# Recurrent layer of a two-layer decoder trunk: two reorderings and a square moved between engines

## Chip, cores and metric

The kernel runs on one core of one Trainium2 chip. The metric is the device time of one execution in microseconds, the median of several runs. The engines are named as the profile names them: PE is TensorE's matmul, PEld its weight load, DVE is VectorE, ACT is ScalarE, POOL is GpSimd, and SP is SyncE, which here issues most of the DMAs. Each engine works through its own list of instructions in order, and the lists are tied to each other by semaphores alone.

## What is computed

The program is a trunk of two layers for 2048 tokens of width 1024: gated linear attention, a mixture of experts, a recurrent layer (Griffin's RG-LRU), a second mixture of experts, and a final norm. Only the recurrent layer is touched. Cut to what matters, it is:

```
h  = rmsnorm(x, norm_w)
xb, gb = split(h @ w_in)                      # two branches, 1024 channels each
gate = gelu_tanh(gb)
xc = conv_b + sum over 4 taps of xp[:, tap:tap+seq] * conv_w[tap]
r  = sigmoid(xc @ w_rgate + b_rgate)          # block by block of 256 channels
i  = sigmoid(xc @ w_igate + b_igate)
log_a = -8 * r * softplus(-lam)
a  = exp(log_a)
mult = sqrt(-expm1(2 * log_a))
hs = scan over tokens of  a * state + xc * i * mult
y  = hs * gate ;  output  y @ w_out
```

The kernel writes the term under the root as a product: with s = tanh(8 * r * softplus(-lam)), the value -expm1(2 log_a) equals s * (1 + a*a), and s is kept above 2^-116 so that the root has a positive argument.

## The kernel before

The recurrent layer is the function `lru`. It runs 16 steps: four groups of 512 tokens, and in each group four blocks of 256 channels. A tile of [128, 2, 512] holds a block's channels on 128 partitions, twice, for 512 tokens. Products in fp32 are made of three matmuls each (`matmul3`, lines 118 to 120): a tile is split into a high part, copied on ACT, and a low part, the difference, made on DVE. So each weight tile (`wx` for the convolved branch, `wg` for the gate, `wr` for the two gates of the recurrence) and each operand passes both ACT and DVE (`split`, lines 1777 and 1878).

While step n works on its group of tokens, it also prepares one tile of 128 rows of the next group: tile t = n + 4, for t below 16, so in steps 0 to 11. DVE adds up the row tile one step earlier (`combine`, lines 1885 and 1886), ACT takes its mean square and root, DVE normalises it to `h` (`normalise`, line 1892), PE transposes it into the two PSUM banks XB (`transpose`, line 1998), and `take_hT` brings it from there into the split tiles `hT_hi` (ACT, line 1794) and `hT_lo` (DVE, line 1899). Those tiles lie partly in a lent buffer, so the profile shows the same instructions under the name `carry_split` in half of the groups.

In the order of PE, step n is: the gate's branch (48 matmuls; here W), the transposes (8; T), the products for the recurrence gates (24; R), and the convolved branch of step n+1 (48; X). W waits for `gate_done` of step n-1, T for `h` and for `take_xb`, R for the low part of `xc`, X for `hT_lo` and for the low part of its weights.

On ACT, step n is: `take_xb`, mean square and root of tile t, the high part of `wx`, `take_xc`, `take_gate` (a table load and the gelu), `take_hT`, the high part of `wg`, `decays` (a table load, four sigmoids, two tanh, a table load, two exp), the high part of `wr`, and `root` (a table load and the square root). `take_gate` overwrites the tile `gate` that the recurrence of step n-1 still reads, so it waits for `y_done`:

```
def take_gate(n):
    after(act, gb_ps_done, n)
    after(act, y_done, n - 1)
    nc.scalar.activation(gate[:], ps[:, GB:GB + 2], ACT.Gelu_apprx_tanh).then_inc(gate_done, 1)
```

On DVE, step n is: `convolve` (released by `take_xb`), `normalise`, the low part of `xc`, `recur` of step n-1 (line 1946 to 1953: a product with the root, two scans, a copy, and the product with the gate that gives `y`), the low part of `wx`, `take_hT`, the low part of `wg`, `gated_input`, `combine`, `ratio` (lines 1938 to 1940), and the low part of `wr`. The steps are thus a pipeline in which the recurrence lags one step.

SP stores `y` of step n-1 after `y_done`, and after it issues the loads of the weights of step n+2, each behind the `lo_done` of the tile that it overwrites.

Of the kernel before, what the change touches and what calls it, by code (L numbers as in the profile page):

```python
# [1630 lines left out]
def lru(nc, k, x_dram, y_rows, early, carry, out_early, w_out, w_in, conv_w, conv_b, w_r, b_r, w_i, b_i, lam, yT_dram):  # L1631
# [3 lines left out]
    with ExitStack() as ctx:  # L1635
# [43 lines left out]
        xc_hi_done, xc_lo_done = m.plain("xc_hi_done"), m.plain("xc_lo_done")  # L1679
        gb_ps_done, gate_done = m.plain("gb_ps_done"), m.plain("gate_done")  # L1680
        rg_ps_done, rg_done, decay_done = m.plain("rg_ps_done"), m.plain("rg_done"), m.plain("decay_done")
        ratio_done, mult_done, y_done = m.plain("ratio_done"), m.plain("mult_done"), m.plain("y_done")
        y_stored = m.plain("y_stored")
        order = m.plain("vector_order")
        block = m.block()
# [4 lines left out]
        def after(eng, sem, i):  # L1690

            if i >= 0:
                eng.wait_ge(sem, i + 1)

        def after_dma(eng, sem, i):
            if i >= 0:
                eng.wait_ge(sem, (i + 1) * DMA)
# [75 lines left out]
        @block.scalar  # L1773
        def _(act):
            def split(kind, n):
                after_dma(act, kind["landed"], 2 * n + 1 if kind is wr else n)
                nc.scalar.activation(kind["hi"][:], kind["raw"][:], ACT.Copy).then_inc(kind["hi_done"], 1)

            def mean_square(t):
                after(act, x_done, t)  # L1780
                after(act, std_done, t - 1)
                nc.scalar.activation(square[:], x[:, t % 2], ACT.Square, accum_out=ss[:]).then_inc(ss_done, 1)

            def root_mean(t):
                after(act, h_done, t - 1)
                after(act, ss_done, t)
                nc.scalar.activation(std[:], ss[:], ACT.Sqrt, bias=k.eps[:, 0:1], scale=1.0 / D)\
                    .then_inc(std_done, 1)

            def take_hT(t, bank):  # L1790
                after(act, hT_ps_done, t)
                buf, cols = tile_columns(t)
                for b in range(2):
                    nc.scalar.activation(hT_hi[buf][:, 4 * b:4 * b + 4, cols],
                                         ps[:, bank + b].rearrange("p (a c) -> p a c", c=P),
                                         ACT.Copy).then_inc(hT_hi_done, 1)

            def take_xb(n):
                after(act, xb_ps_done, n)
                after(act, conv_done, n - 1)  # L1800
                nc.scalar.activation(xb[:, :, TAPS - 1:], ps[:, XB:XB + 2], ACT.Copy).then_inc(xb_done, 1)

            def take_xc(n):
                after(act, conv_done, n)
                after(act, rg_ps_done, n - 1)
                nc.scalar.activation(xc_hi[:], xc[:], ACT.Copy).then_inc(xc_hi_done, 1)
# [6 lines that stand above are left out]
            def decays(n):  # L1813
                at = (n % LRU_BLOCKS) * LCT
                after(act, rg_ps_done, n)
                after(act, y_done, n - 1)
                for c in range(LCT):
                    nc.scalar.activation(a[:, c], ps[:, RG + c], ACT.Sigmoid, bias=par[:, at + c, BR:BR + 1])
                    last = nc.scalar.activation(inp[:, c], ps[:, IG + c], ACT.Sigmoid, bias=par[:, at + c, BI:BI + 1])
                last.then_inc(rg_done, 1)  # L1820
                after(act, rg_done, n)
                for c in range(LCT):
                    last = nc.scalar.activation(s_[:, c], a[:, c], ACT.Tanh, scale=par[:, at + c, SP:SP + 1])
                last.then_inc(decay_done, 1)
                after(act, decay_done, 2 * n)
                for c in range(LCT):
                    last = nc.scalar.activation(a[:, c], a[:, c], ACT.Exp, scale=par[:, at + c, MSP:MSP + 1])
                last.then_inc(decay_done, 1)

            def root(n):  # L1830
                after(act, ratio_done, n)
                nc.scalar.activation(s_[:], s_[:], ACT.Sqrt).then_inc(mult_done, 1)

            mean_square(0)
            root_mean(0)
            for t in range(GT):
                take_hT(t, 2 * (t % 2))
                if t + 1 < GT:
                    mean_square(t + 1)
                    root_mean(t + 1)  # L1840
                if t:
                    split(kinds[t - 1], 0)
            act.wait_ge(par_in, (TAPS + 4) * DMA)
            nc.scalar.activation(soft[:], par[:, :, SP], ACT.Abs).then_inc(soft_done, 1)
            act.wait_ge(soft_done, 1)
            nc.scalar.activation(soft[:], soft[:], ACT.Exp, scale=-1.0).then_inc(soft_done, 1)
            act.wait_ge(soft_done, 2)
            nc.scalar.activation(soft[:], soft[:], ACT.Ln, bias=1.0).then_inc(soft_done, 1)
            for n in range(STEPS):
                t = n + GT  # L1850
                take_xb(n)
                if t < NT:
                    mean_square(t)
                    root_mean(t)
                if n + 1 < STEPS:
                    split(wx, n + 1)
                take_xc(n)
                take_gate(n)
                if t < NT:
                    take_hT(t, XB)  # L1860
                if n + 1 < STEPS:
                    split(wg, n + 1)
                decays(n)
                if n + 1 < STEPS:
                    split(wr, n + 1)
                root(n)

        @block.vector
        def _(dve):
# [25 lines left out]
            def take_hT(t, bank):  # L1895
                buf, cols = tile_columns(t)
                for b in range(2):
                    after(dve, hT_hi_done, 2 * t + b)
                    last = nc.vector.tensor_tensor(
                        hT_lo[buf][:, 4 * b:4 * b + 4, cols], ps[:, bank + b].rearrange("p (a c) -> p a c", c=P),  # L1900
                        hT_hi[buf][:, 4 * b:4 * b + 4, cols].bitcast(F32), ALU.subtract)
                last.then_inc(hT_lo_done, 1)
# [28 lines left out]
            def gated_input(n):  # L1931
                after(dve, rg_done, n)
                step.add(nc.vector.tensor_tensor(inp[:], inp[:], xc[:], ALU.mult))

            def ratio(n):
                after(dve, decay_done, 2 * n + 1)
                after_dma(dve, y_stored, n - 1)
                step(nc.vector.tensor_tensor(y[:], a[:], a[:], ALU.mult))
                step(nc.vector.tensor_scalar(y[:], y[:], 1.0, None, ALU.add))
                nc.vector.scalar_tensor_tensor(out=s_[:], in0=s_[:], scalar=2.0 ** -116, in1=y[:],  # L1940
                                               op0=ALU.max, op1=ALU.mult).then_inc(ratio_done, 1)

            def recur(n):
                at = (n % LRU_BLOCKS) * LCT
                after(dve, mult_done, n)
                step(nc.vector.tensor_tensor(inp[:], inp[:], s_[:], ALU.mult))
                for c in range(LCT):
                    step.add(nc.vector.tensor_tensor_scan(inp[:, c], a[:, c], inp[:, c],
                                                          last_h[:, at + c:at + c + 1], ALU.mult, ALU.add))
                after(dve, gate_done, n)  # L1950
                step.wait()
                step.add(nc.vector.tensor_copy(last_h[:, at:at + LCT].unsqueeze(2), inp[:, :, GROUP - 1:]))
                nc.vector.tensor_tensor(y[:], inp[:], gate[:], ALU.mult).then_inc(y_done, 1)
                step.wait()
# [16 lines left out]
            for n in range(STEPS):  # L1971
                t = n + GT
                convolve(n)
                if t < NT:
                    normalise(t)
                take_xc(n)
                if n:
                    recur(n - 1)
                if n + 1 < STEPS:
                    split(wx, n + 1)  # L1980
                if t < NT:
                    take_hT(t, XB)
                if n + 1 < STEPS:
                    split(wg, n + 1)
                gated_input(n)
                if t + 1 < NT:
                    combine(t + 1)
                ratio(n)
                if n + 1 < STEPS:
                    split(wr, n + 1)  # L1990
# [186 lines left out]
```

## Time and profile before

| | us |
|---|---|
| median of 3 runs | 3014.01 (3011.21 to 3019.95) |
| the profiled execution, its own time | 3014.33 |
| span from its first to its last instruction | 3012.6 |
| mean granted clock of PE over the span | 0.945 |
| busy over the span: PE, PEld, DVE, ACT, POOL | 2619.9, 2100.4, 1820.9, 1647.7, 590.5 |

The recurrent layer lies between about 1601 and 2130 us of the span. Its first `take_xb` starts at 1629.39 us and the last write of `y` ends at 2125.5 us. A timeline row gives an instruction's start and duration, the engine, the line, what it writes and reads, and, in brackets, how long its engine had been idle before it and which instruction ended that. Matmuls overlap, so their durations add up to more than the time they take.

### The profile page before, as it was taken

Reading aid. Unit: us, or ns where it says so; the run is one execution under the profiler, and the core shown is the slowest. Engines: PE = TensorE matmul, PEld = TensorE weight load, DVE = VectorE, ACT = ScalarE, POOL = GpSimd, SP = SyncE. Lnnn points to the kernel's source line nnn. Section 1 sums busy time; section 2 is a strip of 40 time slices with the busy share of each in tenths; the row PEclk is TensorE's granted clock in tenths of the full one; section 3 lists DMA queues with packets and bytes.
Section 4 is the critical chain, followed back from the end, with each engine's and each line's share of the span. In section 5 each row is a group of like instructions: output and inputs, shape, how many; then the busy total and the mean of one; then the engine's idle time right before and its main releaser. Section 6 shows DMA issues by size and latency. Waiting matters only on the chain. (4 is left out here: it accounts for less than half of the span.)

```text
span 3012.6 us, 41660 instructions
## 1 busy us (share of the span) xinstructions
PE 2619.9 (87%) x12246; PEld 2100.4 (70%) x12246; DVE 1820.9 (60%) x3169; ACT 1647.7 (55%) x2260; POOL 590.5 (20%) x795
## 2 busy tenths in 40 slices
PE   6999999999799599999976999999599589999850
PEld 4878878788688477777755777777488467777640
DVE  4555555554456566565636888877465577556546
ACT  5565565554344366565635666675444376555532
POOL 0000000000011344555430000000011255545420
PEclk9999999999899799999987999999799799999985
DMA  3223223331445589789866545451444599877867
GB/s 122 90 91 101 89 91 105 104 107 57 142 155 167 173 295 312 273 281 323 271 218 215 175 166 168 144 171 63 128 154 147 178 350 337 289 264 265 307 237 293
DMA packets 388258, 573.61 MB, mean 190 GB/s; under 512 B 33408, under 2 KB 304000, under 8 KB 384000
## 3 DMA queue, kind: packets, MB, share of 16 engines
q1 hardware_dynamic: 353104, 457.23, 45.8%
q0 software_dynamic: 32688, 105.99, 9.4%
q10 hardware_dynamic: 2304, 8.39, 0.7%
q8 instruction: 81, 1.33, 0.2%
q14 instruction: 81, 0.66, 0.1%
HBM read 449.32 MB, written 122.22 MB: 190 GB/s over the span
## 5 line engine op out<-in xcount | busy, mean ns | idle before, releaser
L1445 DVE TENSOR_TENSOR experts_gu_lo<-carry_raw,experts_gu_hi 128x1024 fp32r<-128x1024 f32 x256 | 296.6, 1220 | 64.4 <-ACT experts_gu_hi L1404 62.4
L1327 POOL DMA_INDIRECT experts_rows<-h_rows,experts_source_now x194 | 269.8, 1391 | 274.0 <-PE experts_ps L1497 129.3
L118 PE MATMUL experts_ps<-experts_gu_hi,experts_hT_hi 128*128 128x512 f32 x760 | 316.3, 416 | 3.0 <-issue 3.0
L119 PE MATMUL experts_ps<-experts_gu_lo,experts_hT_hi 128*128 128x512 f32 x760 | 300.3, 395 | 0.0
L120 PE MATMUL experts_ps<-experts_gu_hi,experts_hT_lo 128*128 128x512 f32 x760 | 299.9, 395 | 0.0
L1404 ACT ACTIVATE experts_gu_hi<-carry_raw 128x1024 fp32r<-128x1024 f32 x256 | 250.2, 1057 | 52.5 <-DMA carry_raw<-in_moe_w_up 42.8
L1456 DVE TENSOR_TENSOR experts_hT_lo<-experts_ps,experts_hT_hi 128x512 fp32r<-128x512 f32 x194 | 133.2, 687 | 240.6 <-ACT experts_hT_hi L1383 233.6
L963 POOL MEMSET route_empty<- 128x512 int32 x2 | 1.1, 564 | 1322.1 <-POOLq L160 1322.1
L118 PE MATMUL route_ps<-route_w_hi,route_src_hi 128*128 128x512 f32 x512 | 208.6, 407 | 45.7 <-DVE route_src_lo L1029 45.7
L1396 ACT ACTIVATE experts_y<-experts_ps,experts_by_block 128x1024 f32<-128x1024 f32 x99 | 110.6, 1117 | 213.8 <-DMA y_rows<-experts_y,experts_target_now 208.4
L119 PE MATMUL route_ps<-route_w_lo,route_src_hi 128*128 128x512 f32 x512 | 203.4, 397 | 0.0
L120 PE MATMUL route_ps<-route_w_hi,route_src_lo 128*128 128x512 f32 x512 | 203.1, 397 | 0.0
L1497 PE MATMUL experts_ps<-ident,experts_rows 128*128 128x128 f32 x776 | 121.1, 279 | 93.4 <-DMA experts_rows<-h_rows,experts_source_now 90.7
L118 PE MATMUL experts_ps<-experts_wd_hi,experts_aT_hi 128*128 (+1 forms) x396 | 172.1, 435 | 26.8 <-DVE experts_aT_lo L1461 22.7
L1497 PEld LDWEIGHTS experts_ps<-ident,experts_rows 128*128 128x128 f32 x776 | 92.8, 142 | 136.1 <-issue 109.9
L120 PEld LDWEIGHTS experts_ps<-experts_gu_hi,experts_hT_lo 128*128 128x128 f32 x760 | 142.6, 188 | 34.6
L118 PEld LDWEIGHTS experts_ps<-experts_gu_hi,experts_hT_hi 128*128 128x128 f32 x760 | 143.0, 188 | 29.6 <-issue 3.5
L119 PE MATMUL experts_ps<-experts_wd_lo,experts_aT_hi 128*128 (+1 forms) x396 | 161.9, 409 | 0.0
L119 PEld LDWEIGHTS experts_ps<-experts_gu_lo,experts_hT_hi 128*128 128x128 f32 x760 | 143.5, 189 | 25.7
L120 PE MATMUL experts_ps<-experts_wd_hi,experts_aT_lo 128*128 (+1 forms) x396 | 161.3, 407 | 0.0
L1451 DVE TENSOR_TENSOR experts_wd_lo<-ahead_wd_raw,experts_wd_hi 128x2048 fp32r<-128x2048 f32 x64 | 146.7, 2293 | 8.3 <-ACT experts_wd_hi L1410 7.0
L975 POOL DMA_INDIRECT expert_lists<-route_entry,route_place_int x64 | 61.7, 964 | 437.1 <-DVE route_place_int L1094 427.3
(322 smaller groups left out, 6757.1 us busy)
## 6 DMA issues: line engine op xcount, KB each, us to landing
carry_raw<-in_moe_w_gate SPq DMA_DIRECT2D x64, 1024.0 KB
carry_raw<-in_moe_w_up SPq DMA_DIRECT2D x64, 1024.0 KB
ahead_wd_raw<-in_moe_w_down SPq DMA_DIRECT2D x64, 1024.0 KB
gla_w_raw<-in_gla_w_in SPq DMA_DIRECT2D x32, 1024.0 KB, 7.3
ahead_wd_raw<-in_lru_w_in SPq DMA_DIRECT2D x32, 1024.0 KB
gla_w_raw<-in_gla_w_in SPq DMA_DIRECT2D x32, 512.0 KB, 5.1
route_src<-oT_rows SPq DMA_DIRECT2D x32, 512.0 KB
x_rows<-route_x_new SPq DMA_DIRECT2D x32, 512.0 KB, 2.9
```

The lines of the kernel that those rows point to most:

```text
L118: nc.tensor.matmul(out, w_hi, x_hi, start=first, stop=False)
L119: nc.tensor.matmul(out, w_hi, x_lo, start=False, stop=False)
L120: return nc.tensor.matmul(out, w_lo, x_hi, start=False, stop=last)
L963: pool.memset(empty[:, :, 1], 0)
L975: pool.indirect_dma_start(lists_out, bass.IndirectOffsetOnAxis(place_int[:, j, c:c + 1].bitcast(U32), 0), entry[:, j, c], None).then_inc(s ...
L1327: pool.indirect_dma_start(rows[:, b], None, h_halves[b], bass.IndirectOffsetOnAxis(source_now[b][:].bitcast(U32), 0))\
L1396: nc.scalar.activation(y[:].rearrange("p (b c) -> p b c", b=2), ps[:, Y:Y + 2], ACT.Copy, scale=by_block[:, bass.ds(i + (LAG - 2), 1), 1]. ...
L1404: nc.scalar.activation(gu_hi[:, slot(e), of_part(c)], gu_raw[:, slot(e), of_part(c)], ACT.Copy)\
L1445: nc.vector.tensor_tensor(gu_lo[:, slot(e), of_part(c)], gu_raw[:, slot(e), of_part(c)], gu_hi[:, slot(e), of_part(c)].bitcast(F32), ALU.s ...
L1451: nc.vector.tensor_tensor(wd_lo[:, slot(e)], wd_raw[:, slot(e)], wd_hi[:, slot(e)].bitcast(F32), ALU.subtract).then_inc(wd_lo_done, 1)
L1456: nc.vector.tensor_tensor(hT_lo[:, of_half(b)], ps[:, HT_ + b].rearrange("p (a c) -> p a c", c=P), hT_hi[:, of_half(b)].bitcast(F32), ALU. ...
L1497: last = nc.tensor.transpose(ps[:, HT_ + b, c * P:(c + 1) * P], rows[:, b, c * P:(c + 1) * P], k.ident[:])
```

## The change

Three things are moved or replaced, and no tile is added.

1. On ACT, `take_hT` comes ahead of `take_gate`. On DVE, the low part of `wx` and `take_hT` come ahead of `recur` of the step before.
2. The square of the decay, `a * a`, is made on ACT with the function Square, behind the exp, into the same tile `y`. The wait for the store of the former `y` moves to ACT with it.
3. `ratio` on DVE becomes one instruction, (y + 1) * s. The lower bound of s, which was fused into it, is a pass of its own (`guard`), which stands ahead of `combine`.

```diff
@@ scalar
                 last.then_inc(decay_done, 1)
+                after(act, decay_done, 2 * n + 1)
+                after_dma(act, y_stored, n - 1)
+                nc.scalar.activation(y[:], a[:], ACT.Square).then_inc(square_done, 1)
...
                 take_xc(n)
-                take_gate(n)
                 if t < NT:
                     take_hT(t, XB)
+                take_gate(n)
                 if n + 1 < STEPS:
                     split(wg, n + 1)
@@ vector
+            def guard(n):
+                after(dve, decay_done, 2 * n)
+                step.add(nc.vector.tensor_scalar(s_[:], s_[:], 2.0 ** -116, None, ALU.max))
+
             def ratio(n):
-                after(dve, decay_done, 2 * n + 1)
-                after_dma(dve, y_stored, n - 1)
-                step(nc.vector.tensor_tensor(y[:], a[:], a[:], ALU.mult))
-                step(nc.vector.tensor_scalar(y[:], y[:], 1.0, None, ALU.add))
-                nc.vector.scalar_tensor_tensor(out=s_[:], in0=s_[:], scalar=2.0 ** -116, in1=y[:],
-                                               op0=ALU.max, op1=ALU.mult).then_inc(ratio_done, 1)
+                after(dve, square_done, n)
+                step.wait()
+                nc.vector.scalar_tensor_tensor(out=s_[:], in0=y[:], scalar=1.0, in1=s_[:],
+                                               op0=ALU.add, op1=ALU.mult).then_inc(ratio_done, 1)
...
                 take_xc(n)
-                if n:
-                    recur(n - 1)
                 if n + 1 < STEPS:
                     split(wx, n + 1)
                 if t < NT:
                     take_hT(t, XB)
+                if n:
+                    recur(n - 1)
                 if n + 1 < STEPS:
                     split(wg, n + 1)
                 gated_input(n)
+                guard(n)
                 if t + 1 < NT:
                     combine(t + 1)
                 ratio(n)
```

## Rows read from the trace of the kernel before

**Rows 1.** The page: busy time, share and count of each engine.
```profile
PE 2619.9 (87%) x12246; PEld 2100.4 (70%) x12246; DVE 1820.9 (60%) x3169; ACT 1647.7 (55%) x2260; POOL 590.5 (20%) x795
```

**Rows 2.** Waits, 1658 to 2125 us: total, times, longest.
```profile
ACT L1811 <- DVE lru_y L1953: 97.4, 15, 6.5
...
PE lru_ps L118 <- DVE lru_hT_lo L1899: 12.7, 7, 2.3
...
PE lru_ps L118 <- DVE carry_split L1899: 5.5, 4, 2.1
...
PE lru_ps L118 <- DVE lru_wx_lo L1878: 3.3, 3, 1.3
```

**Rows 3.** Windows: steps 0 to 11, then 12 to 14; columns as headed.
```profile
core 0: us, PE busy (x) PEld busy (x) DVE busy (x) ACT busy (x) POOL busy (x), PEclk, DMA share, GB/s
...
1629.39:2001.89 372.50, 354.32 (x1543) 284.57 (x1542) 309.85 (x340) 255.72 (x290) 0.00 (x0) 0.99 0.46 154
2001.89:2092.04 90.15, 86.28 (x366) 68.16 (x366) 64.56 (x70) 56.53 (x58) 0.00 (x0) 1.00 0.38 129
```

**Rows 4.** Timeline of ACT, step 2.
```profile
1689.32 1.00 ACT L1801 ACTIVATE lru_xb<-lru_ps 128x1024 f32<-128x1024 f32 x1
...
1703.43 1.28 ACT L1811 ACT_TABLE_LOAD   x1 [6.54 <-DVE lru_y L1953]
...
1705.64 1.08 ACT L1794 ACTIVATE lru_hT_hi<-lru_ps 128x512 fp32r<-128x512 f32 x2
1706.59 1.92 ACT L1777 ACTIVATE lru_wg_hi<-ahead_wd_raw 128x2048 fp32r<-128x2048 f32 x1
...
1714.93 1.34 ACT L1827 ACTIVATE lru_a<-lru_a,lru_early_par 128x512 f32<-128x512 f32 x2
1716.18 1.04 ACT L1777 ACTIVATE lru_wr_hi<-lru_early_wr_raw 128x1024 fp32r<-128x1024 f32 x1
1717.24 1.28 ACT L1832 ACT_TABLE_LOAD   x1
1719.55 1.06 ACT L1832 ACTIVATE lru_s<-lru_s 128x1024 f32<-128x1024 f32 x1 [1.03 <-DVE lru_s L1940]
1720.52 1.01 ACT L1801 ACTIVATE lru_xb<-lru_ps 128x1024 f32<-128x1024 f32 x1
```

**Rows 5.** Timeline of DVE, step 2.
```profile
1695.90 1.29 DVE L1892 SCALAR_TENSOR_TENSOR lru_h<-lru_early_x,lru_rstd,lru_early_gain 128x1024 f32<-128x1024 f32 x1
...
1698.24 1.22 DVE L1946 TENSOR_TENSOR lru_inp<-lru_inp,lru_s 128x1024 f32<-128x1024 f32 x1
...
1702.13 1.22 DVE L1953 TENSOR_TENSOR lru_y<-lru_inp,lru_gate 128x1024 f32<-128x1024 f32 x1
1703.27 2.28 DVE L1878 TENSOR_TENSOR lru_wx_lo<-ahead_wd_raw,lru_wx_hi 128x2048 fp32r<-128x2048 f32 x1
1706.27 1.29 DVE L1899 TENSOR_TENSOR lru_hT_lo<-lru_ps,lru_hT_hi 128x512 fp32r<-128x512 f32 x2 [0.71 <-ACT lru_hT_hi L1794]
...
1716.30 1.23 DVE L1938 TENSOR_TENSOR lru_y<-lru_a 128x1024 f32<-128x1024 f32 x1 [0.40 <-ACT lru_a L1827]
1717.57 0.69 DVE L1939 TENSOR_SCALAR lru_y<-lru_y 128x1024 f32<-128x1024 f32 x1
1718.29 1.23 DVE L1940 SCALAR_TENSOR_TENSOR lru_s<-lru_s,lru_y 128x1024 f32<-128x1024 f32 x1
```

**Rows 6.** Timeline of PE, step 2: transposes, first X, first W of step 3.
```profile
1698.81 1.03 PE L1998 MATMUL lru_ps<-ident,lru_h 128*128 128x128 f32 x8
...
1707.61 0.50 PE L118 MATMUL lru_ps<-carry_split,lru_wx_hi 128*128 128x512 f32 x1 [2.25 <-DVE lru_hT_lo L1899]
...
1718.87 0.40 PE L118 MATMUL lru_ps<-carry_split,lru_wg_hi 128*128 128x512 f32 x1
```

**Rows 7.** Matmuls of X on hT_lo: ns of one, shortest, median, longest.
```profile
L119 PE MATMUL lru_ps<-lru_hT_lo,lru_wx_hi x128: 392/397/632, 1739.2 to 2089.0; 128*128 128x512 f32 x128
```

**Rows 8.** Timeline of ACT: mean square and root of step 0, root of step 15.
```profile
1630.31 1.05 ACT L1782 ACTIVATE lru_square<-lru_early_x 128x1024 bf16<-128x1024 f32 x1
...
1631.53 1.28 ACT L1787 ACT_TABLE_LOAD   x1
...
2119.31 1.06 ACT L1832 ACTIVATE lru_s<-lru_s 128x1024 f32<-128x1024 f32 x1 [1.98 <-DVE lru_s L1940]
```

More of the change, by code:

```diff
@@ L1681, in lru @@
         rg_ps_done, rg_done, decay_done = m.plain("rg_ps_done"), m.plain("rg_done"), m.plain("decay_done")
-        ratio_done, mult_done, y_done = m.plain("ratio_done"), m.plain("mult_done"), m.plain("y_done")
+        square_done, ratio_done = m.plain("square_done"), m.plain("ratio_done")
+        mult_done, y_done = m.plain("mult_done"), m.plain("y_done")
         y_stored = m.plain("y_stored")
```

## Prediction

> **What bounds the kernel now.** I read the page's busy shares first, then the waits of the recurrent layer, then its windows, and last the three engines' timelines of one step. The busy shares put PE first, at 87% [rows 1]. The waits seem to say what to do about it: in this layer PE stood 12.7 + 5.5 us for the low part of the transposed rows and 3.3 us for the low part of wx [rows 2], 21.5 us together. But the longest wait of all is ACT's: 97.4 us in 15 waits of up to 6.5 us at line 1811, the gate's table load, for y [rows 2]. The windows give the pace: steps 0 to 11 took 372.5 us, 31.0 us each, and steps 12 to 14 took 90.15 us, 30.05 us each [rows 3].
>
> So which wait ends last in a step? I follow step 2, with its take_xb at 1689.32 as zero [rows 4]. The next take_xb starts at 1720.52, that is at +31.20. The product X that it reads was finished before: PE's next instruction in order, the first matmul of W of step 3, had started at 1718.87 [rows 6], 1.65 us earlier. What take_xb was behind is root on its own engine, from 1719.55 for 1.06 us [rows 4]. So PE is not what sets the pace, although it waits. The ring that does goes through ACT and DVE:
>
> - take_xb at 0 releases the convolution on DVE; after it and the low part of xc, recur of step 1 starts at 1698.24, +8.92 [rows 5];
> - its last product, y, runs from 1702.13 for 1.22 us and ends at +14.03 [rows 5];
> - the gate's table load, which waited 6.54 us for it, starts at +14.11; take_hT follows at +16.32, the high part of wg at +17.27, and the exp ends at 1714.93 + 1.34, +26.95 [rows 4];
> - ratio's three DVE passes start at 1716.30 and end at 1718.29 + 1.23 = 1719.52, root starts at once at +30.23, and take_xb follows 0.97 us later, at +31.20 [rows 4, 5].
>
> Every link but the convolution's is either a wait for y or the engine's own queue. PE's 2.25 us before X in this step [rows 6] lie beside the ring.
>
> **The change, part by part.** I keep take_xb as zero and put the new order through the same durations.
>
> *Transposed rows ahead of the recurrence (DVE).* Behind the low part of xc there are now three things: wx, take_hT, recur. The low part of wx costs 2.28 us, and 2.20 once the 0.08 us are off by which such an instruction overlaps the one before it (y ends at 1703.35, wx had started at 1703.27); the pair of take_hT costs 1.29 less 0.08, 1.21 [rows 5]. Does DVE wait in between? The normalised tile is there at 1695.90 + 1.29, +7.87 [rows 5]. In the new order PE is early (below), so the transposes start then, take 1.03 us [rows 6] and end at +8.9; the first half of the high part, half of ACT's 1.08 us [rows 4], is there at about +9.6, while wx holds DVE until +11.2. So nothing is waited for, and recur starts 3.41 us later than before, at +12.33. Nothing hides this: recur's y ends at +17.44, and take_gate, unchanged, waits for y before it may overwrite the gate.
>
> *Transposed rows ahead of the gate (ACT).* take_hT runs at +9 in time in which ACT waits for y anyway. That takes its 0.95 us (1705.64 to 1706.59 [rows 4]) out of the ring behind the gate. The high part of wg thus starts at 17.52 + 2.21 = +19.73 where it started at +17.27, and the exp ends 2.46 us later, at +29.41. Queued behind the gate's wait on ACT are wg, decays, wr, root and the next take_xb, and for that one DVE's next convolution waits.
>
> *The square on ACT, the guard on DVE.* DVE loses the product of 1.23 us behind the exp [rows 5]. The bound of s, a tensor_scalar like the added one of 0.69 us [rows 5], takes the addition's place in DVE's total and moves ahead of combine, where DVE has 0.40 us of waiting for the exp [rows 5] and now 1.05 us more for Square, so it costs nothing; without that cover it would cost 0.69 us. But root needs ACT as well, and ACT is in order: behind the exp come now Square, the high part of wr, root's table load. The nearest rows for Square are the same function in the mean square, 1.05 us, and root's 1.06 us on a tile of this shape [rows 4, 8]; the next starts some 0.09 us before its end, so 0.97 us. With 0.03 us for its wait, 1.06 us from wr to the table load, and 1.28 + 0.02 us for that [rows 4], root starts 0.03 + 0.97 + 1.06 + 1.30 = 3.36 us behind the exp, where it started 1719.55 - 1716.27 = 3.28 us behind it. DVE's single pass ends earlier, at 0.03 + 1.05 + 0.04 + 1.23 = 2.35 us behind the exp, and waits for nobody. So this part gains nothing in a step: +0.08 us. Its bounds are -0.9 (Square wholly beside other work) and +0.2.
>
> *PE and the queues.* W, T, R and X take about 28.9 us of a step (31.20 less the 2.25 us before X [rows 4, 6]). In the new order X no longer waits for the transposed rows, nor for wx, which is earlier. It ends about 26 us behind take_xb, W ends at +37, and the next T can start only at 33.7 + 7.9 = +41.6. PE gets some 4.8 us of idle time in a step, in front of the transposes instead of behind them. On SP the store of y leaves 3.4 us later, with the weight loads of step n+2 behind it. Those tiles are not read before the next step, more than 10 us on, and the rows x and y of the next tiles stand ahead of that wait.
>
> *Sum.* Steps 1 to 11: 2.46 + 0.08 = 2.54 us each, 27.9 us. Step 0 has no recurrence to delay, and in step 1 PE is not early yet; I take 1.3 us more for both, between 0 and 2.5. Steps 12 to 14 have no transposed rows, but their wx is ahead of recur too: 2.20 + 0.08 us each, 6.8 us. Step 15 has no wx and no wr; there Square, 1.08 us, and the table load, 1.30 us, stand in place of the 0.02 + 1.28 + 1.98 us between exp and root [rows 8]: -0.9 us. Together 27.9 + 1.3 + 6.8 - 0.9 = **+35.1 us**. On the profiled execution's 3014.33 us that gives 3049.4; this execution lies 0.3 us above the median, so 3049.
>
> One page speaks the other way. The Trainium skill's "Perfetto Trace Analysis", section "Identifying Performance Opportunities", has one find the most contended engine and then close the gaps on it, by asking what releases them. With PE's 87% that leads to the rows it waits for, and its sum would be that of the first rival.
>
> **The rivals.**
>
> *PE sets the pace (faster).* If X's start released the next step, taking away PE's waits for transposed rows and for wx would give back up to 21.5 us [rows 2]: 2993 us. For it speaks that PE waits before X in 11 of 12 steps with transposes. Against it: X was ready 1.65 us before take_xb took it [rows 4, 6]. It decides only if y comes early enough for ACT, that is if recur ended before the transposes are there; in the new order it starts behind them. Between the two, a time within 0.3% would need the ring to grow by less than 0.6 us a step, and no row shows such a cover.
>
> *Square brings a table load of its own.* Each change of function set costs 1.28 us here, and the next instruction starts at once [rows 4]. A load in each of 16 steps would add 20.6 us: 3070 us. Against it: in step 0 Square ran at 1630.31 without a load, and the load for the root came only behind it, at 1631.53 [rows 8]; in step 2 it needed none either. The skill's "ScalarE: Activation LUTs", section "Table sets: the hidden batching unit", names relu, copy, identity and abs as those that every set holds, and its section on the table load puts a switch at about 2.66 us; by that figure, an estimate, the rival would cost 42.6 us. The trace's 1.28 us, with no drain behind it, decides.
>
> *PE falls to its low clock.* With 4.8 us idle in each step the granted clock may fall from 2.4 to 1.2 GHz more often; over steps 0 to 11 it was 0.99 of full speed [rows 3]. A matmul took 0.632 instead of 0.397 us in the low stretches [rows 7]; at that ratio all along, PE needs 28.9 x 1.59 = 46 us a step, and the layer takes some 170 us longer: 3185 us. It decides where a step holds more than 4.8 / 0.37 = 13 us of low clock; below that the idle time pays. The skill's "TensorE: Matmul & The Clock Gate", Part 1, has the clock follow how busy the engine has been; by that rule such a fall is likelier than before, and the rows show no fall that lasted.
>
> **How the numbers follow.** The forecast gets 0.89, the faster rival 0.04, the table load 0.03, the low clock 0.02, and 0.02 remain for a time within 0.3%. That bound, 9 us, is about what a measurement of this kernel can tell from no change. The forecast's own range: 2.2 to 2.9 us a step in 11 steps (24 to 32), 0 to 2.5 for the start, 6.0 to 7.2 for steps 12 to 14, -0.9 to 0 at the end, so +29 to +42 us, 3043 to 3056. With 2 to 4 us on either side for the spread of the runs it is 3041 to 3060. The other cases lie outside with 0.11, so the range isn't wider. Slower 0.89 + 0.03 + 0.02 = 0.94, same 0.02, faster 0.04.
>
> **What would show it.** In the changed profile take_xb should follow take_xb by about 33.7 us in steps 2 to 11 and by 32.3 in steps 12 to 14, with root directly ahead of each. The gate's table load should wait longer behind take_hT, about 7.4 us, until y at +17.4. recur should start at +12.3. No wait of PE's for hT_lo should be left, and instead one of some 4.8 us for h before the transposes. Square should take 1.05 us without a load, and root should wait for its table load, not for DVE. I am wrong if recur isn't late, if the gate starts before +17, or if PE becomes the one for which take_xb waits.

## Result and the profile after

The changed kernel is slower: 3052.7 us, median of 4 runs (3050.68 to 3058.66), against 3015.82 us for the kernel before in the same comparison; the ratio is 1.0126, 95% interval 1.0104 to 1.0148. The forecast was 3049. The profiled execution took 3050.68 us, 36.35 us more than that of before. From the first take_xb to the end of the last y it is 2161.92 - 1630.59 = 531.33 us against 496.13, so 35.2 us of that lie in the recurrent layer; 1.2 us came about ahead of it, where nothing was changed.

The page gives PE, DVE and ACT nearly the shares that they had [rows 1]. DVE lost 19.3 us of work, ACT gained 19.6, and that says nothing about the 35 us:

```profile
PE 2641.8 (87%) x12246; PEld 2115.8 (69%) x12246; DVE 1801.6 (59%) x3153; ACT 1667.3 (55%) x2276; POOL 587.3 (19%) x795
```

The waits of the layer (1658 to 2165 us) do say something. PE's waits for hT_lo and for the low part of wx [rows 2] are gone, as the change meant them to be. In their place PE waits for the normalised rows, ahead of the transposes, and in steps 12 to 15, which have no transposes, for the low part of xc (13.4 us, against 0.8 before). And ACT's wait for y, the longest before, has grown from 97.4 to 108.6 us, although take_hT now fills part of it:

```profile
ACT L1812 <- DVE lru_y L1959: 108.6, 15, 8.9
DVE lru_wg_lo L1882 <- ACT lru_wg_hi L1778: 60.2, 14, 4.3
...
PE lru_ps L2005 <- DVE lru_h L1896: 33.1, 10, 4.4
...
PE lru_ps L118 <- DVE lru_xc_lo L1932: 13.4, 4, 4.1
```

The windows (steps 0 to 11, steps 12 to 14, and then two steps by themselves, 3 and 4) answer to [rows 3]. Twelve steps take 401.38 instead of 372.50 us, three take 97.35 instead of 90.15:

```profile
core 0: us, PE busy (x) PEld busy (x) DVE busy (x) ACT busy (x) POOL busy (x), PEclk, DMA share, GB/s
1630.59:2031.97 401.38, 368.14 (x1563) 296.07 (x1562) 294.48 (x329) 269.19 (x301) 0.00 (x0) 0.96 0.44 143
...
2031.97:2129.32 97.35, 86.49 (x356) 68.73 (x355) 60.91 (x66) 59.71 (x62) 0.00 (x0) 0.96 0.35 119
...
1728.21:1761.92 33.71, 30.71 (x136) 24.55 (x135) 25.13 (x28) 22.32 (x27) 0.00 (x0) 1.00 0.48 156
1761.92:1795.64 33.72, 29.32 (x119) 23.56 (x118) 25.13 (x28) 22.33 (x27) 0.00 (x0) 0.90 0.47 156
```

ACT's timeline of step 2 answers to [rows 4]. With take_xb at 1694.50 as zero: take_hT at +9.12, then 7.31 us of waiting for y, the gate's table load at +17.51, wg at +19.73, the exp's end at +29.40, and then Square, wr, the table load and root with no gap, and take_xb at +33.71:

```profile
1694.50 1.01 ACT L1802 ACTIVATE lru_xb<-lru_ps 128x1024 f32<-128x1024 f32 x1
...
1703.62 1.08 ACT L1795 ACTIVATE lru_hT_hi<-lru_ps 128x512 fp32r<-128x512 f32 x2 [1.55 <-PE lru_ps L2005]
1712.01 1.28 ACT L1812 ACT_TABLE_LOAD   x1 [7.31 <-DVE lru_y L1959]
...
1714.23 1.91 ACT L1778 ACTIVATE lru_wg_hi<-ahead_wd_raw 128x2048 fp32r<-128x2048 f32 x1
...
1722.56 1.34 ACT L1828 ACTIVATE lru_a<-lru_a,lru_early_par 128x512 f32<-128x512 f32 x2
1723.93 1.06 ACT L1832 ACTIVATE lru_y<-lru_a 128x1024 f32<-128x1024 f32 x1
1724.89 1.04 ACT L1778 ACTIVATE lru_wr_hi<-lru_early_wr_raw 128x1024 fp32r<-128x1024 f32 x1
1725.95 1.28 ACT L1836 ACT_TABLE_LOAD   x1
1727.24 1.06 ACT L1836 ACTIVATE lru_s<-lru_s 128x1024 f32<-128x1024 f32 x1
1728.21 1.01 ACT L1802 ACTIVATE lru_xb<-lru_ps 128x1024 f32<-128x1024 f32 x1
```

DVE's timeline of the same step answers to [rows 5]. The low part of wx and take_hT stand without a gap ahead of recur, which starts at +12.33. DVE then waits 4.30 us for wg, because ACT is still behind y:

```profile
1703.42 2.29 DVE L1882 TENSOR_TENSOR lru_wx_lo<-ahead_wd_raw,lru_wx_hi 128x2048 fp32r<-128x2048 f32 x1
1705.63 1.28 DVE L1903 TENSOR_TENSOR lru_hT_lo<-lru_ps,lru_hT_hi 128x512 fp32r<-128x512 f32 x2
1706.83 1.22 DVE L1952 TENSOR_TENSOR lru_inp<-lru_inp,lru_s 128x1024 f32<-128x1024 f32 x1
...
1710.72 1.22 DVE L1959 TENSOR_TENSOR lru_y<-lru_inp,lru_gate 128x1024 f32<-128x1024 f32 x1
1716.24 2.29 DVE L1882 TENSOR_TENSOR lru_wg_lo<-ahead_wd_raw,lru_wg_hi 128x2048 fp32r<-128x2048 f32 x1 [4.30 <-ACT lru_wg_hi L1778]
...
1721.28 0.69 DVE L1941 TENSOR_SCALAR lru_s<-lru_s 128x1024 f32<-128x1024 f32 x1
...
1725.02 1.23 DVE L1946 SCALAR_TENSOR_TENSOR lru_s<-lru_y,lru_s 128x1024 f32<-128x1024 f32 x1 [0.66 <-ACT lru_y L1832]
```

PE's timeline, the transposes of steps 3, 4 and 5, which answer to [rows 6]: the wait is now in front of them, and in step 4 they ran at the low clock, 1.94 instead of 1.07 us:

```profile
1736.23 1.07 PE L2005 MATMUL lru_ps<-ident,lru_h 128*128 128x128 f32 x8 [2.97 <-DVE lru_h L1896]
...
1769.94 1.94 PE L2005 MATMUL lru_ps<-ident,lru_h 128*128 128x128 f32 x8 [4.40 <-DVE lru_h L1896]
...
1803.64 1.07 PE L2005 MATMUL lru_ps<-ident,lru_h 128*128 128x128 f32 x8 [1.91 <-DVE lru_h L1896]
```

ACT in step 15, which has neither wx nor wr, answers to the last of [rows 8]. Root starts 2.40 us behind the exp's end (2153.31) instead of 3.28:

```profile
2153.34 1.06 ACT L1832 ACTIVATE lru_y<-lru_a 128x1024 f32<-128x1024 f32 x1
2154.41 1.28 ACT L1836 ACT_TABLE_LOAD   x1
2155.71 1.06 ACT L1836 ACTIVATE lru_s<-lru_s 128x1024 f32<-128x1024 f32 x1
```

### The profile page after: what moved, and what is told of

It is laid out like the page before. It is cut to its first block and busy times, and to the rows that moved or that the text cites. A ratio compares the mean times of both kernels' runs of the same rounds, so it can differ in the third digit from the quotient of the medians.

```text
span 3048.9 us, 41676 instructions
## 1 busy us (share of the span) xinstructions
PE 2641.8 (87%) x12246; PEld 2115.8 (69%) x12246; DVE 1801.6 (59%) x3153; ACT 1667.3 (55%) x2276; POOL 587.3 (19%) x795
## 5 line engine op out<-in xcount | busy, mean ns | idle before, releaser
L1327 POOL DMA_INDIRECT experts_rows<-h_rows,experts_source_now x194 | 259.7, 1338 | 264.2 <-PE experts_ps L1497 113.3
```

What stands on the lines that cost most here:

```text
L1327: pool.indirect_dma_start(rows[:, b], None, h_halves[b], bass.IndirectOffsetOnAxis(source_now[b][:].bitcast(U32), 0))\
```

## Experiments

The theory: a ring through ACT and DVE (take_xb, convolution, recur, y, gate, wg, decays, root, the next take_xb) sets the pace, and what stands ahead of y on DVE or behind y on ACT is paid in full. The rivals: PE sets the pace; Square costs the time; PE's low clock does. The kernel before had 3014.7 to 3016.7 us beside these runs. Steps 2 to 11 are compared from take_xb to take_xb; before, those ten took 312.57 us, in the changed kernel 337.47.

**The reorderings alone.** The changed kernel's order in the kernel before:

```diff
 # scalar                          # vector
-take_gate(n)                      -if n: recur(n - 1)
 if t < NT: take_hT(t, XB)          if n + 1 < STEPS: split(wx, n + 1)
+take_gate(n)                       if t < NT: take_hT(t, XB)
                                   +if n: recur(n - 1)
```

> The two reorderings alone; the square, the added one and the bound of s stay on DVE as before. Theory (the ring through ACT and DVE: everything put ahead of recur delays y, and the gate waits for y): 2.46 us a step in steps 1 to 11, about 1.3 us for the first two steps, 2.2 us in steps 12 to 14, and no gain in the last step: +35 us against before, so about 0.9 us above the changed kernel. Rival (ACT is the engine in the ring, so the Square put on it is what costs): about the time of before, within 5 us.

3050.35 us, ratio 1.0116 (1.0092 to 1.0141): the whole loss. Ten steps took 336.35 us, 1.12 less than in the changed kernel; 0.36 of that is one late copy in the changed kernel (below), and 0.08 us a step remain for Square. Steps 12 to 14 have only wx ahead of recur, and took 96.76 instead of 90.15 us: 2.20 a step.

**The square alone.** The order of the kernel before, with Square on ScalarE and the guard:

```diff
+nc.scalar.activation(y[:], a[:], ACT.Square).then_inc(square_done, 1)
...
-step(nc.vector.tensor_tensor(y[:], a[:], a[:], ALU.mult))
-step(nc.vector.tensor_scalar(y[:], y[:], 1.0, None, ALU.add))
...
```

> The square on ScalarE and the guard alone; the order on both engines as before. Theory: root moves from 3.28 to about 3.36 us behind the exp, 0.08 us a step, less 0.9 us in the last: within 2 us of before. Rival (Square is what costs): 1.05 us or more in each of 16 steps, +17 us or more.

3015.38 us, ratio 0.9999 (0.9989 to 1.0009): no change, so Square isn't the cause. Its ten steps took 313.11 us, 0.05 us a step more than before, and the last step, from take_xb to the end of y, 32.60 instead of 33.47. ACT's timeline behind the exp shows why 1.23 us less work on DVE buys nothing: root doesn't wait, ACT is busy right up to it.

```profile
1717.37 1.34 ACT L1828 ACTIVATE lru_a<-lru_a,lru_early_par 128x512 f32<-128x512 f32 x2
1718.74 1.06 ACT L1832 ACTIVATE lru_y<-lru_a 128x1024 f32<-128x1024 f32 x1
1719.71 1.04 ACT L1778 ACTIVATE lru_wr_hi<-lru_early_wr_raw 128x1024 fp32r<-128x1024 f32 x1
1720.77 1.28 ACT L1836 ACT_TABLE_LOAD   x1
1722.06 1.06 ACT L1836 ACTIVATE lru_s<-lru_s 128x1024 f32<-128x1024 f32 x1
```

**ScalarE's order alone.**

```diff
 # scalar only; vector as before
-take_gate(n)
 if t < NT: take_hT(t, XB)
+take_gate(n)
```

> Only ScalarE takes the transposed rows ahead of the gate; VectorE keeps recur first, and the ratio stays on it. Theory: the 0.95 us of take_hT leaves the ring and nothing is put ahead of y, so steps 1 to 11 take about 30.25 instead of 31.2 us: -10 us against before. Rival (PE sets the pace, through hT_lo): hT_lo comes only some 0.7 us earlier, because VectorE takes it behind recur and wx, and in the steps where PE waited 2 us it would be worth at most that: no more than -7 us. Rival (the low clock of PE costs the time): no change, as PE's idle time stays.

3006.02 us, ratio 0.9968 (0.9956 to 0.9979), -9.8 us: this half of the reordering is a gain. A step of steps 2 to 11 takes 30.23 us. PE still waits for hT_lo, 12.3 us in 11 waits (from 1658 to 2085 us):

```profile
PE lru_ps L118 <- DVE lru_hT_lo L1899: 7.9, 7, 1.3
...
PE lru_ps L118 <- DVE carry_split L1899: 4.4, 4, 1.1
```

So PE's waits fell by 5.9 us from 18.2 [rows 2], less than the 9.8 us that the kernel gained: PE's waits were not what the steps were paying for.

**wx put back behind recur.** In the changed kernel:

```diff
 take_xc(n)
-if n + 1 < STEPS: split(wx, n + 1)
 if t < NT: take_hT(t, XB)
 if n: recur(n - 1)
+if n + 1 < STEPS: split(wx, n + 1)
```

> The changed kernel, with the low part of wx put back behind recur: VectorE's order is take_hT, recur, wx. Theory: wx's 2.20 us leave the time ahead of y, but take_hT now waits for the high part until about 9.6 us, so y is 1.9 us later than before instead of 3.4; less 0.95 us for ScalarE's order and with 0.08 us for Square that is +1.0 to +1.1 us a step in 11 steps, nothing in steps 12 to 14 but 0.1: +12 us against before (3 or 4 us either way), 24 us below the changed kernel.

3049.79 us, ratio 1.0118 (1.0092 to 1.0144): a miss. I had expected +12 us and got +34. Steps 12 to 14 behave as expected (90.74 us together), but steps 2 to 11 take 34.46 us. The expectation took over from the prediction that PE is early, so that the transposes are done by +9. They aren't. Here is PE, first X, transposes, next X:

```profile
1745.22 0.77 PE L118 MATMUL lru_ps<-lru_hT_hi,lru_wx_hi 128*128 128x512 f32 x1 [3.82 <-DVE lru_wx_lo L1882]
...
1769.12 1.03 PE L2005 MATMUL lru_ps<-ident,lru_h 128*128 128x128 f32 x8
...
1779.48 0.77 PE L118 MATMUL lru_ps<-lru_hT_hi,lru_wx_hi 128*128 128x512 f32 x1 [3.82 <-DVE lru_wx_lo L1882]
```

And DVE in between:

```profile
1770.82 1.29 DVE L1903 TENSOR_TENSOR carry_split<-lru_ps,carry_split 128x512 fp32r<-128x512 f32 x2 [2.67 <-ACT carry_split L1795]
1772.02 1.22 DVE L1952 TENSOR_TENSOR lru_inp<-lru_inp,lru_s 128x1024 f32<-128x1024 f32 x1
...
1777.05 2.28 DVE L1882 TENSOR_TENSOR lru_wx_lo<-ahead_wd_raw,lru_wx_hi 128x2048 fp32r<-128x2048 f32 x1
```

This is a second ring, now through PE: X and W 23.90 us at a mean clock of 0.94 (22.40 at 1.00 in the kernel before, from 1707.61 to 1730.01), transposes and the wait for the high part 1.70, take_hT 1.20, recur 5.03, wx and the start of X 2.43, together 34.26 us, which is the distance of the two X. With recur behind the transposes and wx behind recur, PE's next product waits for a recurrence that waits for PE. In the changed kernel wx is ahead of recur and this ring is open; there PE is early, as the prediction had it. The windows of X and W, with wx behind recur:

```profile
1745.22:1769.12 23.90, 23.90 (x97) 19.15 (x98) 16.83 (x20) 18.97 (x22) 0.00 (x0) 0.94 0.57 190
```

And in the kernel before:

```profile
1707.61:1730.01 22.40, 22.40 (x96) 18.14 (x97) 18.55 (x22) 16.98 (x20) 0.00 (x0) 1.00 0.54 186
```

**take_hT put back behind recur.** In the changed kernel, DVE's order is wx, recur, take_hT:

```diff
 if n + 1 < STEPS: split(wx, n + 1)
-if t < NT: take_hT(t, XB)
 if n: recur(n - 1)
+if t < NT: take_hT(t, XB)
```

> The changed kernel with VectorE's take_hT put back behind recur: its order is wx, recur, take_hT. PE's products then no longer wait for anything behind recur except hT_lo at about 17.4 us, which is later than the recurrence's gates end. Theory, with the second ring that the kernel with wx behind recur has shown (X, W, transposes, take_hT, recur, wx): that ring is open here, as recur doesn't wait for the transposes. So y is 2.2 us later than before, less 0.95 us, with 0.08 us for Square: +1.3 us a step in steps 1 to 11, 2.3 us in steps 12 to 14, -0.9 in the last: +21 us against before, 32.5 us a step. Rival (take_hT on VectorE is what costs, wx nothing): within 5 us of before. Rival (wx is the whole of it): near the changed kernel.

3036.55 us, ratio 1.0068 (1.0051 to 1.0085): +20.5 us by the ratio, 32.52 us a step. So both of the two things put ahead of recur cost: take_hT 1.2 us in 11 steps (33.75 - 32.52), wx 2.2 in 14 (steps 12 to 14 of the reorderings alone), against the 1.0 us a step that ScalarE's order gives back (31.26 - 30.23).

**A second buffer for the gate.** The gate of step n then waits for y of step n-2:

```diff
-gate = m.sb("gate", [P, LCT, GROUP])
+gate = m.sb("gate", [P, 2, LCT, GROUP])
 def take_gate(n):
-    after(act, y_done, n - 1)
-    nc.scalar.activation(gate[:], ...)
+    after(act, y_done, n - 2)
+    nc.scalar.activation(gate[:, n % 2], ...)
...
```

> The changed kernel with a second buffer for the gate, so that the gate of step n no longer waits for y of step n-1 (it waits for that of n-2). The sigmoids still wait for y, as they overwrite what recur reads. Theory: the 2.2 us of gate table load and gelu and the 1.95 us of the high part of wg move ahead of y; from y the ring is a table load, the sigmoids and what follows, 12.1 us, so a step takes about 17.4 + 12.1 = 29.5 us, and in steps 12 to 14 some 28.2: about -20 us against before and -57 us against the changed kernel. Rival (the gate's wait only shows lateness that comes from elsewhere, the transposes or Square): within 10 us of the changed kernel.

2993.18 us, ratio 0.9918 (0.9892 to 0.9944): -24.7 us against before by the ratio, and some 60 us less than the changed kernel, with its order and its Square kept. That is 4.7 us more than expected, 3.2 of them in the last step, which the expectation had not counted (30.27 instead of 33.47). The window of steps 2 to 11 gives 29.61 us a step:

```profile
1694.79:1990.90 296.11, 292.64 (x1286) 234.50 (x1285) 248.00 (x278) 223.39 (x252) 0.00 (x0) 1.00 0.51 167
```

ACT's wait for y moves to the sigmoids (line 1819), as expected. In the view of the waits, 1658 to 2085 us:

```profile
ACT L1819 <- DVE lru_y L1959: 46.7, 14, 4.8
```

That shows the link at which the loss arose: the late y cost time because the gate's table load, the gelu and wg stood queued behind it.

**wg ahead of the gate too.** In the kernel before, VectorE as it was:

```diff
 take_xc(n)
-take_gate(n)
 if t < NT: take_hT(t, XB)
+if n + 1 < STEPS:
+    after(act, gb_ps_done, n)
+    split(wg, n + 1)
+take_gate(n)
-if n + 1 < STEPS: split(wg, n + 1)
 decays(n)
```

> The kernel before, with ScalarE's order take_xc, take_hT, high part of wg (behind a wait for the product that still reads the old wg), gate. VectorE as before, no Square on ScalarE. Theory: take_hT (0.95 us) and the high part of wg (1.95 us) both leave the ring and run while ScalarE waits for y; the ring falls from 31.2 to about 28.3 us a step, below PE's own 28.9, so PE becomes the bound with about 29 us a step, and about 28.2 in steps 12 to 14: some -30 us against before, 2980 to 2990. PE should then wait for nothing but a few tenths, and take_xb for PE. If the ring is not what sets the pace: no gain beyond that of ScalarE's order alone.

2987.43 us, ratio 0.9905 (0.988 to 0.993), -28.6 us by the ratio: faster than both kernels. Now PE sets the pace, as its busy time shows: in the windows of steps 2 to 11 and 12 to 14 it is busy in 290.33 of 291.56 us and in all of 84.81, at the full clock:

```profile
1685.35:1976.91 291.56, 290.33 (x1281) 233.34 (x1280) 260.08 (x287) 212.88 (x240) 0.00 (x0) 1.00 0.50 170
1976.91:2061.72 84.81, 84.81 (x364) 68.11 (x363) 64.29 (x70) 56.92 (x59) 0.00 (x0) 1.00 0.39 137
```

But take_xb does not wait for PE, as I had expected (0.2 us, once). ACT meets PE's lag further on in its queue, at take_hT, which waits for the transposes. In the view of the waits, 1658 to 2062 us:

```profile
ACT lru_hT_hi L1794 <- PE lru_ps L1999: 29.7, 7, 4.4
...
ACT carry_split L1794 <- PE lru_ps L1999: 17.6, 4, 4.5
```

**That, with Square and two gate buffers.** VectorE's order is that of before, ScalarE's that of the last kernel; Square and the second buffer as in the kernels above.

```diff
 # on the last kernel
+nc.scalar.activation(y[:], a[:], ACT.Square).then_inc(square_done, 1)
...
+gate = m.sb("gate", [P, 2, LCT, GROUP])
...
```

> The order of the fastest kernel so far (ScalarE: take_hT, high part of wg, gate; VectorE: recur first), with Square on ScalarE and two buffers for the gate. Theory: PE sets the pace at about 29.1 us a step as there, so neither Square nor the second buffer shows in the steps; the last step, which no product of PE overlaps, gains 0.9 us by Square and 2.3 us because its gate is ready before y: 3 us less than that kernel, 2980 to 2988. If ScalarE still sets the pace there: up to 2 us a step less, 2960.

2985.73 us, ratio 0.9901 (0.9884 to 0.9917): not to be told apart from the last one. The steps are the same (292.03 us for steps 2 to 11); the last step takes 31.79 instead of 33.48 us, 1.7 us less where 3 were expected (0.9 by Square, 2.3 by the gate). The gate was made before y, but the expectation had no product of PE in this step: the sigmoids then stood 1.51 us for the recurrence gates' product, which PE, the pace-maker now, finished late.

## Why the prediction was right, point by point, and where it was off

**The bound.** The ring through ACT and DVE was the pace-maker. In the changed kernel root is followed by take_xb in every step, and the kernels with only ScalarE's order, with wg ahead of the gate, and with two gate buffers moved the time by about what the ring says, in both directions. Late weight loads, another possible cause, do not show: in the changed kernel's list of the layer's waits no engine waits for a DMA.

**The recurrence behind wx and take_hT.** Forecast: recur at +12.3, the gate's load at +17.5, 2.54 us a step. Measured: +12.33, +17.51, and 337.47 - 312.57 = 24.9 us in ten steps, 2.49 each. The start (steps 0 and 1) took 63.91 instead of 59.93 us; less one step's 2.5 us that is 1.5 extra, where I had put 1.3. That 1.3 was taken from inside its range and not worked out, so its closeness is luck. Of the 1.5 us, 0.62 lie in step 0 (29.32 instead of 28.70), where the gate now stands behind take_hT's wait for the transposes; the prediction did not name this, and with ScalarE's order alone step 0 took 29.30.

**Square and guard.** Forecast +0.08 us a step and -0.9 us in the last. Measured: 0.05 us a step in the kernel with the square alone, 0.08 between the changed kernel and the reorderings alone, and -0.87 us in the last step. The prediction calls every link but the convolution's a wait for y or an engine's own queue; root's 1.03 us behind DVE's ratio [rows 4] is another kind, and Square's 0.97 us on ACT filled just that wait. No table load came with it: its rows stand directly behind the exp, and ACT's count grew by 16, the 16 squares (2276 - 2260 [rows 1]). So that rival falls.

**Steps 12 to 14.** Forecast +6.8 us, measured 97.35 - 90.15 = +7.2. Of the 0.4 us, 0.36 lie in one step, 12, in which the copy behind the scans started 0.46 us after them; in the other steps it is 0.10. It happened in step 8 as well. What delays it isn't settled.

**The sum.** The layer's terms were forecast at 27.9 + 1.3 + 6.8 - 0.9 = 35.1 us and measured at 27.4 + 1.5 + 7.2 - 0.9 = 35.2. The mechanism is shown, but that the sums meet within 0.1 us is luck: errors of -0.5, +0.2 and +0.4 cancel.

**PE's idle time: mis-sized.** I had 4.8 us a step before the transposes. The waits show 33.1 us in 10, 3.3 each. The term that was off is PE's 28.9 us a step, which holds at the full clock. With the idle time the clock did fall, in most steps for one stretch, and the mean over steps 0 to 11 went from 0.99 [rows 3] to 0.96. Behind steps 3 and 5, at a mean clock of 1.00, the next wait was 4.40 us; behind step 4, at 0.90, it was 1.91. So the slower products ate part of the idle time and nothing else: step 4 at a mean clock of 0.90 took 33.72 us, step 3 at 1.00 took 33.71. The rival of the low clock got its mechanism and not its price. The rule of the Trainium skill set beside it ("TensorE: Matmul & The Clock Gate", Part 1), that the clock follows how busy the engine has been, agrees with this fall from 0.99 to 0.96.

The price of that rival was also misread, though the forecast did not hang on it. The prediction took it from durations, 0.632 over 0.397 us [rows 7], but matmuls overlap. By their starts they follow each other every 0.427 us at the low clock (six in 2.56 us from 1772.53 on, in step 4) and every 0.233 us at the full one (twelve in 2.80 us from 1776.04 on). That is a ratio of 1.83 and not 1.59, and by it 4.8 us of idle time pay for some 10.6 us of low clock, not 13.

**PE sets the pace: wrong here.** Its 21.5 us of waits did go away, and the kernel lost 35 us. The Trainium skill's "Perfetto Trace Analysis", section "Identifying Performance Opportunities", has one close the gaps of the most contended engine; by its 87% that was PE, and closing these gaps did not pay. In these runs PE is the engine to work on only once the ring is shorter than PE's own work, as in the kernel with wg ahead of the gate, where PE is busy in 290.33 of 291.56 us.

## What to carry over

An idle gap on the busiest engine is worth closing only if the work that it releases is waited for: follow one step until the same instruction comes round again, and see which engine's queue ends there. In such a ring, ask of each thing that is moved forward what it stands in front of; here the half of the reordering that used ACT's waiting time gained 10 us, and the half that delayed the one result that ACT waited for lost some 45. The 45 are a difference (35 lost by both, 10 gained by one); DVE's order alone was not run. Moving the square from DVE to ACT bought nothing in the steps, because ACT works in order, is in the ring, and had root queued behind it; it paid only in the last step, 0.87 us, where ACT had been waiting.

## What was not expected of the hardware

That the fall of PE's clock cost the changed kernel nothing. In eight of steps 2 to 11 it came behind waits of 2.9 to 4.4 us ahead of the transposes, and these steps stayed at 33.7 us, but for the late copy of step 8. Behind the waits of steps 3 and 5, 2.97 and 1.91 us, the mean clock of the step was 1.00. Where PE is in the ring, as with wx put back behind recur, X and W took 1.5 us more in a step in which their mean clock was 0.94. With PE idle in only 1.2 of 291.56 us, in the kernel with wg ahead of the gate, the mean clock over the ten steps was 1.00.
